# Deriving the second tile's norm as a sum of two scaled terms, and moving bias loads and low-weight products, in a two-block transformer kernel

## The diff under test

Seven edits. (1) At boundaries 1 and 3, tile 1's new norm input is computed as `post*gain*rstd + x*gain`, with `x*gain` and `post*gain` formed ahead of the row factor; the stale factor `rs_pre` isn't multiplied in for that tile, and the residual itself is written after. (2) In `wide_by_tile`, at all four entries, the low-weight products of piece `n` run after both tiles at 256 columns, and not first for tile 0 and then for tile 1 at 128 columns each; tile 1's transposes, now always followed by four `keep_warm` matmuls, come straight after tile 0's high products. (3) The low part of the `pw1` bias is made after boundary 2, not before it. (4) The first block's bias products of `pw1` come near its end, not at its start. (5) The four bias products ahead of `pw2` are issued within the transposes before it. (6) In the entry of the second stage (`narrow`), the low products of pieces 0 and 1 for tile 1 come inside tile 1's loop. (7) The first `tall` after it starts on the high part of its piece and takes the low part last.

```diff
@@ -300,6 +300,7 @@
         SCALE_LATER = (1, 3)
         junk = AR(0, M, D)
         gain_rows = AR(2048, P, p=KD)
+        post_1, pre_1 = AR(4608, D), AR(5632, D)
         gain_col = st[:, 176:176 + KD]
         ss = st[:, 0:2]
         rstd = st[:, 2:4]
@@ -809,6 +810,27 @@
                         dve.wait_ge(S("ssq"), ssqs[0] + h + 1)
                         link(gain_half(1, h))
 
+                def gain_half_1(h):
+
+                    g = norms[0]
+                    dve.wait_ge(S("ssq"), ssqs[0] + h + 1)
+                    link(tt(post_1[:, half[h]], tall_out(ACC, 1)[:, half[h]], gain[g % 4][:, half[h]], ALU.mult))
+
+                def pre_half_1(h):
+
+                    link(tt(nrm[:, 1, half[h]], post_1[:, half[h]], gain[(norms[0] + 1) % 4][:, half[h]], ALU.mult))
+
+                def add_pre_1(g):
+
+                    next_rstd()
+                    ssqs[0] += 4
+                    for h in half:
+                        stt(nrm[:, 1, h], nrm[:, 1, h], rs_post[:, 1:2], pre_1[:, h], ALU.mult, ALU.add)\
+                            .then_inc(S("normed"), 1)
+                    for h in half:
+                        stt(x[:, 1, h], post_1[:, h], rs_post[:, 1:2], x[:, 1, h], ALU.mult, ALU.add)\
+                            .then_inc(S("x_new"), 1)
+
                 def post_add(m):
 
                     next_rstd()
@@ -856,15 +878,20 @@
                     post_gain(0)
                     if s in SCALE_LATER:
                         post_add_pre(s, 0, g + 1)
+                        link(tt(pre_1, x[:, 1, :], gain[(g + 1) % 4][:, :], ALU.mult))
+                        gain_half_1(0)
                     else:
                         post_add(0)
                         pre_tile(0, g + 1)
-                    post_gain(1, 0)
+                        post_gain(1, 0)
                     low_tile(0, TURN_BANK[s])
-                    post_gain(1, 1)
                     if s in SCALE_LATER:
-                        post_add_pre(s, 1, g + 1)
+                        pre_half_1(0)
+                        gain_half_1(1)
+                        pre_half_1(1)
+                        add_pre_1(g + 1)
                     else:
+                        post_gain(1, 1)
                         post_add(1)
                         lo_half(last + 2, 0)
                         pre_tile(1, g + 1)
@@ -1118,17 +1145,8 @@
                     lo_until(n0 + 4 * MLP_BLOCKS - 3)
                     square(MLP_BLOCKS - 1)
                     hidden_lo(MLP_BLOCKS - 1, act_hl)
-                    if s == 0:
-                        lo_until(n0 + 4 * MLP_BLOCKS - 2)
-                        bias_low(0, bias_pw1)
                     lo_until(n0 + 4 * MLP_BLOCKS - 1)
                     boundary(2 * s + 2, n0 + 4 * MLP_BLOCKS - 1)
-
-                def bias_low(i, dst):
-
-                    dve.wait_ge(S("bias_hi"), i + 1)
-                    tt(dst[64:P, :], rawb[64:P, 1024 * i:1024 * i + 1024], dst[64:P, :].bitcast(F32),
-                       ALU.subtract).then_inc(S("bias_lo"), 1)
 
                 mlp(FIRST["mlp0"], 0)
 
@@ -1155,12 +1173,19 @@
                             ins = tt(zz[b % 2][:, j, blks, :], spec, filt, ALU.mult)
                         ins.then_inc(S("zz"), 1)
 
+                def bias_low(i, dst):
+
+                    dve.wait_ge(S("bias_hi"), i + 1)
+                    tt(dst[64:P, :], rawb[64:P, 1024 * i:1024 * i + 1024], dst[64:P, :].bitcast(F32),
+                       ALU.subtract).then_inc(S("bias_lo"), 1)
+
                 def row_stats(m, h):
 
                     dve.wait_ge(S("inv"), 2 * (2 * h + 1) + m + 1)
                     link(dve.bn_stats(bns[:, m, h, :], ps[:, ACC + 2 * m + h, :]))
 
                 n = FIRST["pw1"]
+                bias_low(0, bias_pw1)
                 lo_until(n + 3)
                 for b in range(4):
                     gated(b)
@@ -2041,7 +2066,7 @@
 
                     need_lows(lows[0] + sum(KD // n for n in TILE_STEP[:m]) + k // TILE_STEP[m] + 1)
 
-                def wide_by_tile(n, turn_bank, between=None, out=False, turn_late=True):
+                def wide_by_tile(n, turn_bank, between=None, out=False):
 
                     def by_tile(v, m):
                         return v.rearrange("p (a t) -> p a t", a=2)[:, :, m * P:(m + 1) * P]
@@ -2056,7 +2081,7 @@
                         return ins
 
                     for m in range(M):
-                        if m == 1 and turn_late:
+                        if m == 1:
                             turn_m(turn_bank, 1)
                             keep_warm(turn_bank, 4)
                         for h in range(2):
@@ -2067,17 +2092,12 @@
                                 for c in range(4):
                                     ins = mm(by_tile(ps[:, UP + c, :], m), wh[:, kk, c * P:(c + 1) * P],
                                              by_tile(act_hl[:, 4 * h + kk, :], m), m == 0 and h == 0 and kk == 0, False)
-                        if m == 0:
-
-                            if not turn_late:
-                                turn_m(turn_bank, 1)
-                            arrived(n)
-                            low_part(n, slice(0, P), range(4))
                     if between:
                         between()
+                    arrived(n)
                     arrived(n + 1)
                     for c in range(4):
-                        low_part(n, slice(P, T), (c,))
+                        low_part(n, slice(0, T), (c,))
                         ins = low_part(n + 1, slice(0, T), (c,))
                         if c == 3:
                             ins.then_inc(S("pe_piece"), 2)
@@ -2094,6 +2114,9 @@
                                 pe.wait_ge(S("normed"), normed[0] + k // 4 + 1)
                             else:
                                 pe.wait_ge(S("normed_1"), k // 4 + 1)
+                            if m == 1 and k == 4:
+                                for b in range(4):
+                                    mm(ps[:, ACC + b, :], sel[:, b % 2, :], bias_pw2, True, False)
                             if m == 0 and k >= 4:
                                 pe.wait_ge(S("z_odd" if k % 2 else "z"), k // 2 - 1)
                             ins = turn(z_bank(k)[:, m * P:(m + 1) * P], nrm[:, m, k * P:(k + 1) * P])
@@ -2118,7 +2141,7 @@
                     pe.wait_ge(S("rows_in"), 16 * 5)
                     turn(ps[:, ACC + 3, 0:VROWS], rows[0:VROWS, 0, :]).then_inc(S("cols"), 1)
 
-                wide_by_tile(W_IN_WIDE[0], ACC, turn_rows, turn_late=False)
+                wide_by_tile(W_IN_WIDE[0], ACC, turn_rows)
                 lows[0] += TILE_LOWS
                 pe.wait_ge(S("cols_read"), 1)
                 for j, (k, kn) in enumerate(TALL_K):
@@ -2238,7 +2261,7 @@
 
                 def mlp(n0, s):
                     blocks = MLP_BLOCKS * s
-                    wide_by_tile(n0, ACC, out=True, turn_late=2 * s + 1 not in SCALE_LATER)
+                    wide_by_tile(n0, ACC, out=True)
                     lows[0] += TILE_LOWS
 
 
@@ -2274,9 +2297,10 @@
                 def pw_bias(b):
 
                     for m in range(M):
-                        mm(ps[:, PW_BANKS[b][m], :], sel[:, b // 2, :], bias_pw1[:, 512 * (b % 2):512 * (b % 2) + 512], True, False)
-
-                def pw_part(n, h, m, bank, parts, by_lows=False):
+                        mm(ps[:, PW_BANKS[b][m], :], sel[:, b // 2, :], bias_pw1[:, 512 * (b % 2):512 * (b % 2) + 512],
+                           b > 0, False)
+
+                def pw_part(n, h, m, bank, parts, by_lows=False, first=False):
 
                     wh, wl = pv_hl(w_hi, n), pv_hl(w_lo, n)
                     for kk in range(4):
@@ -2285,7 +2309,8 @@
                         high = act_hl[:, 4 * h + kk, m * P:(m + 1) * P]
                         low = act_hl[:, 4 * h + kk, T + m * P:T + (m + 1) * P]
                         for lt, w in [((high, wh), (low, wh), (high, wl))[i] for i in parts]:
-                            ins = mm(ps[:, bank, :], lt, w[:, kk, :], False, h == 1 and kk == 3)
+                            ins = mm(ps[:, bank, :], lt, w[:, kk, :], first, h == 1 and kk == 3)
+                            first = False
                     return ins
 
                 def pw(b, h):
@@ -2338,8 +2363,6 @@
                                 ins.then_inc(S("inv"), 1)
 
                 n = FIRST["pw1"]
-                pe.wait_ge(S("bias_lo"), 1)
-                pw_bias(0)
                 for m in range(M):
                     if m == 1:
                         pe.wait_ge(S("dft_in"), 16 * 18)
@@ -2348,11 +2371,13 @@
                         filter_of(1)
                     for h in range(2):
                         pe.wait_ge(S("w_hi"), n + h + 1)
-                        pw_part(n + h, h, m, PW_BANKS[0][m], (0, 1), by_lows=True)
+                        pw_part(n + h, h, m, PW_BANKS[0][m], (0, 1), by_lows=True, first=h == 0)
                     if m == 0:
```

(16 more changed lines are left out.)

## The computation

```python
for i in range(DEPTH):
    h = rms_norm(x, g[0])
    if i % 2 == 0:
        m = parallel_conv_mla(h, ...)          # ends in a product with even_w_out
    else:
        m = conformer_conv(h, odd_w_pw1[j], odd_b_pw1[j], ..., odd_w_pw2[j], odd_b_pw2[j])
    x = x + rms_norm(m, g[1])
    h = rms_norm(x, g[2])
    x = x + rms_norm(squared_relu_mlp(h, mlp_w1[i], mlp_w2[i]), g[3])
...
h = rms_norm_2(x, attn_pre_norm[l])
mix = hybrid_mixer(h, l, w_in[l], ...)
x = x + rms_norm_2(mix, attn_post_norm[l])
h = rms_norm_2(x, ffn_pre_norm[l])
f = (jax.nn.silu(h @ w_gate[l]) * (h @ w_up[l])) @ w_down[l]
x = x + rms_norm_2(f, ffn_post_norm[l])
```

## The kernel as it stood

| what | value |
|---|---|
| time, median of 3 | 922.24 us |
| the profiled execution's own time | 923.78 us |
| its span, granted TensorE clock | 922.0 us, 0.997 |
| TensorE (PE) busy | 901.8 us (98%), 4934 matmuls |
| VectorE (DVE) busy | 689.9 us (75%) |
| ScalarE (ACT) busy | 268.9 us (29%) |
| GpSimd (POOL) busy | 284.0 us (31%) |
| chain that ended last | PE 85%, DVE 8%, ACT 3%, issue 2%, POOL 1%, DMA 1% |
| PE waits for `w_lo` of L750 | 3.0 us in 3 waits, longest 1.6 us |

### One profiled run, no edit

One profiled execution on the slowest core, in us unless ns is written; L12 is line 12 of the kernel. 1 busy time (PEld: TensorE's weight loads), 2 busy tenths in 40 slices (PEclk: granted clock), 3 DMA queues, 4 the chain that ended last, 5 costly groups with the idle time before them and its releaser, 6 DMA issues.

```text
span 922.0 us, 13057 instructions
## 1 busy us (share of the span) xinstructions
PE 901.8 (98%) x4934; PEld 756.7 (82%) x4934; DVE 689.9 (75%) x725; ACT 268.9 (29%) x550; POOL 284.0 (31%) x182
## 2 busy tenths in 40 slices
PE   8999999999999999999999999999999999999997
PEld 6987788888887787688888888888867888888886
DVE  5779879777777775769877777669787687676774
ACT  3537441111112511342111111455586411111112
POOL 5100055444442332136444443200000243333331
PEclk9999999999999999999999999999999999999999
DMA  8851625655558265216655555366502356556641
GB/s 290 283 204 79 219 85 200 226 182 182 182 195 276 99 208 183 92 46 228 201 200 198 200 200 178 107 226 215 219 1 81 104 196 216 190 179 211 192 137 46
DMA packets 82376, 160.29 MB, mean 174 GB/s; under 512 B 5065, under 2 KB 40667, under 8 KB 82337
## 3 DMA queue, kind: packets, MB, share of 16 engines
q1 hardware_dynamic: 82176, 159.68, 50.5%
q10 hardware_dynamic: 160, 0.07, 0.0%
HBM read 158.68 MB, written 1.05 MB: 173 GB/s over the span
## 4 chain that ended last, share of the span: by engine, by line
PE 85%; DVE 8%; ACT 3%; issue 2%; POOL 1%; DMA 1%; DVEq 0%; SPq 0%; POOLq 0%; ACTq 0%
PE ps L1930 82%; PE ps L1934 3%; DVE w_lo L750 2%; ACT arena L1480 1%; DMA x_res<-in_x 1%; ACT w_hi L1476 1%; POOL st L638 0%; ACT arena L1831 0%; DVE nrm L839 0%; DVE st L1292 0%; DVE act_hl L1101 0%; DVE x_res L836 0%; ACT arena L1627 0%; POOL st L637 0%; DVE arena L1416 0%
## 5 line engine op out<-in xcount | busy, mean ns | idle before, releaser
L750 DVE TENSOR_TENSOR w_lo<-raw,w_hi 128x2048 fp32r<-128x2048 f32 (+3 forms) x140 | 325.9, 2354 | 40.0 <-POOL w_hi L731 21.7
L1930 PE MATMUL ps<-act_hl,w_hi 128*128 128x512 f32 (+1 forms) x1088 | 242.0, 369 | 3.6 <-DVE act_hl L909 2.6
L1930 PEld LDWEIGHTS ps<-act_hl,w_hi 128*128 128x128 f32 x1088 | 183.7, 191 | 33.8 <-issue 3.6
L1930 PE MATMUL ps<-w_hi,hl 128*128 128x512 f32 (+2 forms) x680 | 186.7, 384 | 0.6 <-DVE w_lo L750 0.6
L617 POOL TENSOR_SCALAR w_hi<-raw 128x2048 fp32r<-128x2048 f32 x56 | 137.3, 2452 | 157.3 <-PE ps L1930 148.5
L1930 PE MATMUL ps<-w_hi,act_hl 128*128 128x512 f32 (+3 forms) x656 | 181.1, 381 | 2.4 <-DVE w_lo L750 2.4
L1930 PEld LDWEIGHTS ps<-w_hi,hl 128*128 128x128 f32 (+1 forms) x680 | 125.7, 189 | 24.0 <-issue 0.8
L1930 PEld LDWEIGHTS ps<-act_hl,w_lo 128*128 128x128 f32 x1024 | 135.9, 190 | 8.4 <-DVE w_lo L750 0.3
L1930 PEld LDWEIGHTS ps<-w_hi,act_hl 128*128 128x128 f32 x656 | 118.6, 188 | 27.0 <-issue 4.1
L1930 PE MATMUL ps<-act_hl,w_lo 128*128 128x256 f32 (+1 forms) x1024 | 139.4, 281 | 0.0
L1930 PE MATMUL ps<-w_lo,hl 128*128 128x512 f32 (+1 forms) x356 | 108.4, 378 | 0.0
(11 more groups left out here) (212 smaller groups left out, 741.0 us busy)
## 6 DMA issues: line engine op xcount, KB each, us to landing
raw<-in_mlp_w SPq DMA_DIRECT2D x64, 1024.0 KB, 5.2
raw<-in_w_gate SPq DMA_DIRECT2D x22, 512.0 KB, 3.9
raw<-in_w_up SPq DMA_DIRECT2D x22, 512.0 KB, 4.9
raw<-in_w_down SPq DMA_DIRECT2D x11, 1024.0 KB, 5.0
raw<-in_odd_w_pw SPq DMA_DIRECT2D x16, 512.0 KB, 5.4
raw<-in_w_in SPq DMA_DIRECT2D x8, 1024.0 KB, 6.1
raw<-in_even_w_in SPq DMA_DIRECT2D x6, 1024.0 KB, 5.6
raw<-in_even_w_out SPq DMA_DIRECT2D x4, 1024.0 KB, 6.8
```

The lines of the kernel that those rows point to most:

```text
L750: tt(w_lo[slot_of(n)][:, 0:w], raw[slot_of(n)][:, 0:w], w_hi[slot_of(n)][:, 0:w].bitcast(F32), ALU.subtract).then_inc(S("w_split"), 1)
L1930: return pe.matmul(o, l, r, start=start, stop=stop, skip_group_check=True)
```

## Forecast, written ahead of the run

TensorE was taken to bound the kernel, with gains from idle time before its matmuls and work moved into waits. The terms -1.6 + 0.5 - 0.4 - 0.8 - 0.4 = -2.7 us gave 919.5 us, range 918.0 to 921.2.

## Measured

New time over old: 0.9979, so close to no change.

| | before | after |
|---|---|---|
| median of the 13 timed runs beside each other | 922.39 us | 921.58 us |
| lowest and highest of them | 922.03, 925.88 | 919.61, 923.39 |
| the profiled execution's own time, its span | 923.78, 922.0 us | 920.41, 918.6 us |
| TensorE busy, matmuls | 901.8 us, 4934 | 897.8 us, 4882 |
| VectorE busy | 689.9 us | 694.3 us |

The ratio is 0.9979 with a 95% interval of 0.997 to 0.9987: the kernel is 0.2% faster, about 1.9 us (1.2 to 2.8). The medians alone differ by 0.8 us, the means (923.21 and 921.36 us) by 1.9 us. On the 922.24 us of before the ratio gives 920.3 us. The two profiled spans differ by 3.4 us, and the runs of either kernel scatter by 3.8 us, so the answer has to be taken stretch by stretch. Landmarks on TensorE in the chain of waits cut both traces; the durations are differences of the starts given there.

What follows compares the result with a forecast made beforehand.

Steps and rivals of the forecast that it cites:

- A wait of 1.63 us before the first MLP's last piece goes, -1.6 us: First MLP's end: with the bias's low part behind the boundary, TensorE's wait for the last low part goes, -1.6 us.
- Two bias products now stand on the busy path, +0.5 us: First block after boundary 2: its two bias products leave a wait and cost about +0.5 us.
- Four bias products within the transposes, -0.4 us: Before the second pointwise product: four bias products go into the transposes, whose waits hide part, -0.4 of 1.17 us.
- The second stage's entry, -0.8 us: Second stage's entry: earlier freed slots and starting on the high part remove TensorE's 0.78 us idle, -0.8 us.
- Wide low products bring nothing at the first and last entry, as they stood in a wait: First and last entries: sixteen 128-column matmuls (1.98 us) go from each, but stood in a wait for tile 1; no gain.
- At the two MLP entries VectorE sets the end, -0.2 us each: Boundaries 1 and 3: tile 1 arrives about 1 us sooner, but the next product waits for VectorE, -0.2 us each.
- VectorE's extra work may hide nowhere, 925.1 us: Boundaries 1 and 3: unhidden VectorE work costs 2.6 us each, giving 925.1 us; slower by over 0.2% had chance 0.04.

## Afterwards

### Why the prediction was right in its direction and low in its time

The forecast was 919.5 us, from 918.0 to 921.2, and faster. The kernel is faster, by a ratio of 0.9979 (0.997 to 0.9987), which on 922.24 us is 920.3 us, 0.8 us above the forecast. The median of its 13 runs, 921.58 us, lies 0.4 us above the upper end, beside 922.39 us for the kernel before in the same series.

**The main cause of the measured gain is that two waits of TensorE for the low part of a weight piece went.** In the trace before there were three such waits, 3.0 us in all; in the trace after one of 0.6 us is left. The larger is at the end of the first MLP. With the bias's low part put back ahead of boundary 2 and all else changed, TensorE waited 1.62 us there again, that stretch took 166.40 us in place of 164.46, and the kernel 922.87 us, 0.9996 of before. The other is at the second stage's entry: with its old order back, TensorE waited 0.78 us again and the stretch took 39.65 in place of 38.56 us.

Point by point:

- *A wait of 1.63 us before the first MLP's last piece goes, -1.6 us.* Right in mechanism, and the size is met by luck in part: the stretch fell by 1.95 us in the full change and by 1.31 us with the bias moved alone on the kernel before. The 2.82 us of the bias instruction was not its own work: it took 1.22 us elsewhere. In the rest it was held by a conversion on GpSimd, and with the bias moved alone such a conversion held the next weight split instead (0.38 us of wait stayed). The other 0.65 us hangs on the wide low products, which the prediction did not connect with this place: the three kernels with the bias moved and the low products at 128 columns took 165.10 to 165.14 us here, with GpSimd 0.04 to 0.16 us first and a wait of TensorE in each; the three with wide ones took 164.20 to 164.49 us, and there GpSimd's conversion was the one held. That is one trace of each, and in the full change the two began within 0.01 us, so chance isn't ruled out.
- *Two bias products now stand on the busy path, +0.5 us.* With the bias moved alone the next stretch grew by 0.47 us. Right.
- *Four bias products within the transposes, -0.4 us.* Too large: two kernels with the same norm and low products, one without and one with this edit, took 115.65 and 115.44 us from boundary 2 to the second MLP, -0.21 us.
- *The second stage's entry, -0.8 us.* Under-sized: -1.08 us. Beside the 0.78 us wait, TensorE's weight loads and its pipeline had stood too (1.11 us without a weight load before the product).
- *Wide low products bring nothing at the first and last entry, as they stood in a wait.* Right in the mechanism, and a little too kind. In the last entry they went out of the wait (TensorE's idle time before tile 1's transposes grew from 0.56 to 2.31 us), and the 32 that come behind took 4.00 us where 16 of 128 and 16 of 256 columns had taken 3.84, so the entry became 0.15 us longer. A product of 128 columns took 0.124 us (1.98 over 16) and one of 256 columns 0.125 us (4.00 over 32).
- *At the two MLP entries VectorE sets the end, -0.2 us each.* Right: at the second MLP's entry tile 1's high products began 106.48 us behind the transposes of boundary 2 (the one after the first MLP) in place of 107.42, but the entries ended 0.16 and 0.33 us sooner than in a kernel with the old norm and the old low products (113.03 against 113.19, 115.11 against 115.44 us). What brings tile 1 sooner is not the norm alone: the new norm with the low products at 128 columns gave 106.70 us, the old norm with wide ones 106.33.
- *VectorE's extra work may hide nowhere, 925.1 us.* It hid: with the new norm and the old low products the two entries took 112.92 and 115.12 us, against 113.19 and 115.44 us with both old.

**What the prediction missed** is that the two edits at the MLP entries lean on each other. The wide low products end sooner, which frees a weight slot sooner, which starts GpSimd's conversion sooner (114.59 us behind boundary 2's transposes in place of 115.34). With the wide products but the old norm, the conversion began 0.06 us ahead of the VectorE instruction that TensorE waits for, this took 2.37 us in place of 0.69, and the stretch was 117.08 us. With the old norm and the old products it was 115.44 us, and with both new 115.11. The new norm is worth 0.3 us with the old products and 2.0 us with the new ones, because VectorE then is 0.23 us ahead of GpSimd. The prediction priced VectorE's chain, and not who comes first.

**What was off in the number** is that a sum from one trace was taken for the change of the timed runs, with a range for the sum alone. The sum was -2.7 us; the stretches of the two profiled executions, which had the same granted clock, give -3.14 us; the timed ratio gives -1.9 us (-1.2 to -2.8). The timed runs scatter by 3.8 us for either kernel. One part of the scatter is in the traces: TensorE's granted clock was 0.72 from 12 to 18 us in four of the eight profiled executions and 1.00 in four (the first 32 products 5.56 or 4.06 us, so 1.5 us), and 0.58 to 0.69 from 676 to 680 us in four of the eight (the attention stretch about 103.0 us in place of 101.4, so 1.6 us). The 33 runs of the kernel before that were taken beside the variants lay at 921.9 to 922.1 (11 of them), 923.0 to 923.8 (17) and 924.6 to 925.2 us (5), steps that about fit none, one and both of these falls.

Part of the 1.2 us between the timed gain and that of the traces is in the clock of the timed runs. Four of the changed kernel's 13 had a mean granted clock of 0.995 or 0.996, and one of those 33 did. At 0.999 its runs took 919.95 us in the mean (3 runs) against 922.17 (13 runs), at 0.997 921.14 (4 runs) against 923.70 (14 runs), so 2.2 and 2.6 us less at equal clock, though not taken in one series. Its profiled execution, 920.41 us, was the fastest of the four at 0.997. What the others lost stays open. That some of them lose the meeting of VectorE and GpSimd at the first MLP's end (within 0.01 us in the trace, 0.65 us of time) or at the second MLP's entry (0.23 us, up to 2.0 us) would do it, but neither was seen in a trace of that kernel.

### What to carry to other kernels

Before an instruction's duration is taken for its work, look for a twin elsewhere and for what another engine ran beside it: 2.82 us were 1.22 us of work. When an engine off the critical path gets its slot freed sooner, ask which instruction it will now run beside, and whether it comes first by a margin that holds from one execution to the next; 0.23 us ahead or 0.06 us behind decided 1.7 us here. Work that stood in a wait saves nothing there when it is made shorter, however much it is. A gain below 0.3% is better read from stretches between landmarks at equal granted clock than from medians of runs that scatter by more; but one trace shows one outcome of each such meeting, so a gain that hangs on one needs more traces than one.

### What was not expected of the hardware

In these traces VectorE and GpSimd did not share the time when they met; one ran and the other was held. A split of 128x2048 on VectorE took 2.29 us and GpSimd's conversion of one piece 1.91 us when each ran free. With the low products put back at 128 columns GpSimd came first, by 0.16 us, and two splits took 6.20 us. In the changed kernel the second split and the conversion began within 0.01 us of each other, VectorE's ran free, and the two splits took 4.48 us and GpSimd's conversion 4.07 us. The VectorE instructions held were those that read two operands from SBUF: the weight split, the bias's low part, and the squared hidden half (0.69 us alone, 2.37 us behind GpSimd). The one that adds a PSUM operand was not held: 0.46 us behind the start of a conversion that ran from 416.60 to 418.85 us it took 0.69 us, as when alone.

The Trainium skill, page "SBUF — State Buffer", section "SBUF: two separate sides", calls the pair of SBUF ports that the two engines share "an exclusive lock, not a bandwidth split" that goes to whichever starts first, for a VectorE instruction with two SBUF inputs against a GpSimd instruction that reads SBUF. The traces agree on the lock, with 4.48 us against 6.20 us for the same two instructions, and on the two inputs, with the 0.69 us of the instruction that has one of them in PSUM. Which of two starts came first is below what the trace tells apart in the changed kernel (0.01 us).

TensorE's granted clock is not the same in every execution of one kernel family. At the same place, products of 256 columns took 4.06 us for 32 in one execution and 5.56 us in another. The two executions' granted clocks from 12 to 18 us were 1.00 and 0.72, thus at 2.4 GHz throughout and partly at 1.2 GHz. Ahead of the products that took 5.56 us TensorE had idled 2.01 to 2.36 us in four kernels (2.33 in the kernel before). Ahead of those that took 4.06 us it had idled 1.45 to 1.75 us in three, but 2.35 us in the kernel with the bias moved alone, and that one kept 1.00.

The Trainium skill, page "TensorE: Matmul & The Clock Gate", section "What's actually happening", says that the throttled clock is the default and activity releases it. Seven of the eight traces agree with that, as the clock fell behind the longer idle times only; the eighth, with 2.35 us and no fall, shows that the idle time just ahead doesn't settle it. No run here varied that idle time alone.
